# Split operands for the second half of the gate product of layer two, with the norm's weight folded into the split weights

## The chip, the cores and the metric

The kernel runs on one core of one Trainium2 chip. TensorE (PE in the profile) multiplies 128x128 tiles, VectorE (DVE), ScalarE (ACT) and GpSimd (POOL) work on tiles elementwise, SyncE (SP) issues transfers, as ACT does too. The engines run on their own and meet at semaphores. The metric is the time of the whole program on the device in microseconds (us), lower is better.

## The reference

One inference step of a two-layer decoder trunk, over 512 prompt tokens and 8 sample tokens, with a width of 1024. Layer one is a gated linear attention, layer two a stick-breaking attention over shared keys and values, which for the sample tokens also reads 128 pages of a cache. In short, for layer two:

```
h  = h + gla_mixer(rms_norm(h, g_pre[0]))            # layer one
h  = h + sigmoid(rms_norm(h, g_ple[0]) @ w_ple_gate[0]) * (p[0] @ w_ple_up[0])
k, v = split(rms_norm(h, g_kv) @ w_kv)               # shared keys and values
q, g = split(rms_norm(h, g_pre[1]) @ sb_w_in)        # layer two: queries, gate
z  = q . k / sqrt(64) + bias                          # per head, strictly past positions
A[t, s] = sigmoid(z_ts) * prod_{s<j<t} (1 - sigmoid(z_tj))
h  = h + ((A @ v) * silu(g)) @ sb_w_out
h  = h + sigmoid(rms_norm(h, g_ple[1]) @ w_ple_gate[1]) * (p[1] @ w_ple_up[1])
y  = rms_norm(h, g_final)
```

`rms_norm(h, g)` is h times the reciprocal root of its mean square, times the weight g per column. The gate g of layer two and the keys and values are products of the same normalized h; they differ in g alone (`g_pre[1]` for the gate, `g_kv` for keys and values). Outputs are y, the recurrent states and the new keys and values, all in float32.

## The kernel before

**Products.** Tokens lie on the free axis, columns of weights on the partitions. Each product is a phase of jobs; a job is a tile of 128 weight columns, over 8 blocks of 128 rows. From layer two's gate on (phases g1, K, V, wo1, ple1) a job is wide: 520 tokens (512 prompt, 8 sample) in two halves of 260, in two banks of PSUM taken in turns, `pp[m % 2]`. The reciprocal root of the norm comes after the product, when DVE reads the banks (`normed`, L1137), so that the product can start before it is known; the weight g of the norm stands as a column `gcol` and was multiplied into x.

There are two ways to multiply float32. Unsplit phases (wo0, ple0, q1, g1) give PE the float32 words, 16 matmuls a job (L1636). Split phases write each operand as a rounded part hi and a rest lo and add three products, hi·hi, hi·lo and lo·hi: 48 matmuls a job (L1652). For a split job ACT writes the weights' hi (`split_hi`, L671, one cast of 128x1024) and DVE the lo (`split_lo`, L1114, one subtraction of 128x1024); PE waits for the lo. The x of a phase is split once, by `x_hi` on ACT (L680 a cast, L682 with the norm's weight as scale) and `x_lo` on DVE (L1121, or L1123 with the weight).

**Weights.** ACT's queue loads weights in pairs of tiles, 1 MB (`load_pair`, L655): unsplit pairs turn through four buffers, split pairs through two.

**The order around the change.** Each engine's program is written out by hand; what stands there is the order in which it runs. A loop of 24 steps i runs over the jobs of g1 (0 to 7), K (8 to 15) and V (16 to 23). PE does the product of job i; behind step 4 it transposes the sample tokens' scores (L2000), behind step 6 their weights (L2009), and from step 8 on each step adds a product with cache pages of values (L2073). ACT has in step i < 8 a sigmoid of the normalized tile (L709), in steps 4 to 7 two `x_hi` each for keys and values, in step 4 also the eight sigmoids of the sample scores (L969, L970), in step 6 the copies of the sample weights (L975), and from step 7 on the `split_hi` of the next job. DVE has `normed`, the silu product (L1471), in steps 0 to 2 the scores of pages (L1298, L1299), in steps 4 to 7 the `x_lo`, behind step 4 a scan over 2048 columns with a product (L1491, L1493), and from step 7 on the `split_lo` of the next job. A product waits until DVE has read the banks of two jobs before (semaphore `evac`). At quad 8 (step 16, the first value tile) DVE also gathers the rows of the first samples (`sample_rows`: `ob`, L1433, and `frows`), for which PE makes two products (L2084). POOL multiplies some of the cache pages of keys (L621). SP loads the pages into slots (L518).

Of the kernel before, what the change touches and what calls it, by code (L numbers as in the profile page):

```python
# [12 lines left out]
P = 128  # L13
# [35 lines left out]
UNSPLIT = ("wo0", "ple0", "q1", "g1")  # L49

# [3 lines left out]
X_GAIN = (0, GOUT, 16, 8, 32, None, 24)  # L54
# [42 lines left out]
for _p in range(1, NJOBS // 2):  # L97
    _first = PHASES[UNSPLIT[0]][0] // 2
    _native = _first <= _p < PHASES["K"][0] // 2
# [42 lines left out]
def unsplit(job):  # L142
    return phase_of(job) in UNSPLIT

# [71 lines left out]
def build(nc, x_prompt, x_sample, state_gla, cache_k, cache_v, page_table, p_prompt, p_sample,  # L216
# [3 lines left out]
    with ExitStack() as ctx:  # L220
# [123 lines left out]
        w_lo_k0 = at("w_lo_k0", [P, 1024], F32R, off_work)[:]  # L344
# [75 lines left out]
        def split_views(j):  # L420

            lo = w_lo_k0 if j == PHASES["K"][0] else w_lo[j % 2][:]
            return (raw_pair(j // 2)[:, :, P * (j % 2):P * (j % 2) + P],
                    w_hi[j % 2][:].rearrange("p (k n) -> p k n", k=KT), lo.rearrange("p (k n) -> p k n", k=KT))
# [38 lines left out]
        def _(sp):  # L463
# [45 lines left out]
            def load_page(n):  # L509
# [4 lines left out]
                if s == 8 and SLOT_TURN[NSB + n] == 1:  # L514
                    sp.wait_ge(S("sq_summed"), 3 * KT)
                    sp.wait_ge(S("mm"), tiles_through(PHASES["K"][0]))
# [123 lines left out]
        def _(act):  # L640
            own = Steps(act, S("act_steps"))

            def load_pair(p):
# [4 lines left out]
                if (unsplit(2 * p) and p >= whole0 + 4) or (p >= 2 and not unsplit(2 * p) and unsplit(2 * p - 4)):  # L648
                    act.wait_ge(S("mm"), tiles_through(2 * (p - 4) + 1))
                elif PAIR_BUF[p] >= 2:  # L650
# [6 lines left out]
            def split_hi(j):  # L657
# [8 lines left out]
                if j >= 2:  # L666
                    act.wait_ge(S("mm"), tiles_through(PHASES["K"][0] - 3 if unsplit(j - 2) else j - 2))
# [3 lines left out]
                nc.scalar.copy(hi, raw).then_inc(S("w_hi"), 1)  # L671
                if j % 2 == 0 and j and j != PHASES["K"][0]:
                    load_pair(p + 1)
# [233 lines left out]
            def loads_at(j):  # L907
# [3 lines left out]
                if j % 2 == 0 and j // 2 + 3 <= PHASES["K"][0] // 2 + 1:  # L911
                    load_pair(j // 2 + 3)

# [86 lines left out]
            for i in range(24):  # L1000
                j = PHASES["g1"][0] + i
                if i < 8:
                    loads_at(j)
                    sum_page(j)
                    if i == 7:
# [99 lines left out]
        def _(dve):  # L1105
            own = Steps(dve, S("dve_steps"))

            def split_lo(j):
# [5 lines left out]
                nc.vector.tensor_tensor(lo, raw, hi.bitcast(F32), ALU.subtract).then_inc(S("w_split"), 1)  # L1114
# [337 lines left out]
            for i in range(24):  # L1452
# [4 lines left out]
                if i == 7:  # L1457
# [5 lines left out]
                if i < 8:  # L1463
                    normed(j, g1T[:, u, :])
# [714 lines left out]
```

## Time and profile before

| | before |
|---|---|
| median of 3 runs | 894.2 us (889.58 to 895.02) |
| the profiled execution | 887.94 us, span 886.2 us |
| PE busy | 845.2 us, 95% |
| ACT, DVE, POOL busy | 52%, 63%, 31% |
| granted TensorE clock, mean | 0.995 |

The span runs from the first instruction to the last one in the profile; the time of the execution lies around it. Times in rows are microseconds from the span's start. A granted clock of 1.00 is TensorE's full 2.4 GHz, 0.50 is 1.2 GHz. In a timeline a row starts at its first number and lasts its second; xN at its end says that N instructions of the same form follow one another and share the row. Successive instructions on an engine overlap a little, so the distance between starts is shorter than the duration shown.

### The profile page before, as it was taken

The numbers are of one execution on the slowest core, as the hardware profiler recorded it, in microseconds if no ns is written. First come the engines' busy times: TensorE is split into PE (matmuls) and PEld (weight loads), VectorE is DVE, ScalarE is ACT, GpSimd is POOL, SyncE is SP. The second block draws the span as 40 slices with busy tenths as digits, with TensorE's granted clock in tenths as the row PEclk, the third lists the DMA queues.
The fourth block names the chain that finished last, engine by engine and source line by source line (L and its number), as shares of the span: only waits on it lengthen the run. The fifth ranks groups of instructions, "written<-read, shape, count | busy, mean of one in ns | idle before, by whom it ended". The sixth has DMA issues, their size and how long they took to land.

```text
span 886.2 us, 14857 instructions
## 1 busy us (share of the span) xinstructions
PE 845.2 (95%) x5071; PEld 586.2 (66%) x5071; DVE 554.2 (63%) x680; ACT 457.2 (52%) x1534; POOL 279.1 (31%) x150
## 2 busy tenths in 40 slices
PE   5999999989999999999999999999989999999995
PEld 3566667767754444444478877878744444799995
DVE  4545375798847779979995722222277767555553
ACT  5611383237657776768673411212287766534433
POOL 3000000956766998985870000000100000021110
PEclk9999999999999999999999999999999999999997
DMA  9799868656599998979995079988898889221202
GB/s 340 266 399 380 320 223 303 204 171 222 202 323 363 380 309 311 349 288 351 355 338 190 1 265 338 360 322 305 295 345 303 298 286 354 98 97 48 95 1 97
DMA packets 109436, 232.52 MB, mean 262 GB/s; under 512 B 7474, under 2 KB 66553, under 8 KB 109361
## 3 DMA queue, kind: packets, MB, share of 16 engines
q1 hardware_dynamic: 50992, 172.16, 53.3%
q10 hardware_dynamic: 58368, 59.41, 20.0%
q8 instruction: 40, 0.66, 0.3%
q14 instruction: 36, 0.29, 0.1%
HBM read 220.41 MB, written 11.14 MB: 261 GB/s over the span
## 4 chain that ended last, share of the span: by engine, by line
PE 75%; DVE 10%; DMA 5%; ACT 5%; issue 3%; POOL 1%; SPq 1%; ACTq 0%; POOLq 0%; DVEq 0%
PE pp L1652 18%; PE pp L1639 15%; PE pp L1655 12%; PE pp L2073 6%; PE pp L2030 4%; DVE slot L1298 2%; PE pp L2057 2%; PE pp L1616 2%; PE pp L2044 2%; PE pp L1636 2%; PE pp L1667 2%; DMA slot<-in_cache_v_dram 1%; DMA slot<-in_cache_k_dram 1%; DVE w_lo L1114 1%; DMA slot<-in_gla_w_in_dram 1%
## 5 line engine op out<-in xcount | busy, mean ns | idle before, releaser
L621 POOL TENSOR_TENSOR slot<-slot,qb 128x1024 f32<-128x1024 f32 x95 | 248.0, 2641 | 100.5 <-DMA slot<-in_cache_k_dram 63.3
L1299 DVE TENSOR_REDUCE zall<-slot 128x16 f32<-128x1024 f32 x99 | 119.1, 1214 | 18.6 <-POOL slot L621 17.5
L1114 DVE TENSOR_TENSOR w_lo<-w_raw,w_hi 128x1024 fp32r<-128x1024 f32 x57 | 80.3, 1410 | 75.1 <-ACT w_hi L671 75.1
L827 ACT ACTIVATE slot<-slot 128x64 f32<-128x64 f32 x464 | 110.9, 240 | 24.4 <-POOL slot L621 24.3
L671 ACT CAST w_hi<-w_raw 128x1024 fp32r<-128x1024 f32 x58 | 60.5, 1045 | 75.8 <-PE pp L1655 38.8
L827 ACT ACTIVATION_READ_ACCUMULATOR slot<-slot 128x1 f32 x464 | 86.6, 187 | 0.0
L1639 PE MATMUL pp<-xn,w_raw 128*128 128x512 f32 x192 | 84.3, 593 | 0.5 <-ACT xn L682 0.5
L1639 PE MATMUL pp<-xn,w_unsplit 128*128 128x512 f32 x192 | 83.9, 592 | 0.0
L1655 PE MATMUL pp<-xa_hi,w_hi 128*128 128x512 f32 x200 | 81.5, 408 | 1.6 <-DVE w_lo L1114 1.6
L1652 PE MATMUL pp<-xb_hi,w_hi 128*128 128x260 f32 x384 | 79.2, 287 | 1.0 <-DVE w_lo L1114 0.9
L1655 PE MATMUL pp<-xa_hi,w_lo 128*128 128x512 f32 x200 | 78.8, 394 | 0.0
L1655 PE MATMUL pp<-xa_lo,w_hi 128*128 128x512 f32 x200 | 78.6, 393 | 0.0
L1652 PE MATMUL pp<-xb_lo,w_hi 128*128 128x260 f32 x384 | 77.3, 283 | 0.0
L1652 PE MATMUL pp<-xb_hi,w_lo 128*128 128x260 f32 x368 | 74.1, 283 | 0.0
L1298 DVE TENSOR_TENSOR slot<-slot,qb 128x1024 f32<-128x1024 f32 x33 | 70.1, 2126 | 0.0
L1639 PEld LDWEIGHTS pp<-xn,w_unsplit 128*128 128x128 f32 x192 | 36.5, 190 | 44.2 <-issue 44.0
L1639 PEld LDWEIGHTS pp<-xn,w_raw 128*128 128x128 f32 x192 | 36.1, 190 | 44.4 <-issue 43.2
L2073 PE MATMUL pp<-slot,zs 128*32 128x512 f32 x480 | 61.5, 598 | 2.8 <-DVE frows L1442 1.6
L1507 DVE TENSOR_TENSOR_SCAN pcum<-pcum,ones 128x256 f32<-128x256 f32 (+1 forms) x64 | 49.3, 811 | 23.8 <-ACT psig L988 23.8
L1652 PEld LDWEIGHTS pp<-xb_hi,w_hi 128*128 128x128 f32 x384 | 58.8, 188 | 2.8 <-DVE w_lo L1114 1.1
L1652 PEld LDWEIGHTS pp<-xb_lo,w_hi 128*128 128x128 f32 x384 | 59.3, 188 | 0.0
L1652 PEld LDWEIGHTS pp<-xb_hi,w_lo 128*128 128x128 f32 x368 | 56.7, 188 | 0.0
(319 smaller groups left out, 1438.8 us busy)
## 6 DMA issues: line engine op xcount, KB each, us to landing
slot<-in_cache_k_dram SPq DMA_DIRECT2D x128, 512.0 KB, 5.6
slot<-in_cache_v_dram SPq DMA_DIRECT2D x120, 512.0 KB, 5.4
w_raw<-in_gla_w_in_dram ACTq DMA_DIRECT2D x12, 1024.0 KB, 8.4
slot<-in_gla_w_in_dram SPq DMA_DIRECT2D x24, 512.0 KB, 9.7
w_raw<-in_w_kv_dram ACTq DMA_DIRECT2D x8, 1024.0 KB, 10.5
w_raw<-in_w_ple_gate_dram ACTq DMA_DIRECT2D x6, 1024.0 KB, 5.1
s<-in_state_gla_dram SPq DMA_DIRECT2D x1, 4096.0 KB, 25.2
out_dram<-s ACTq DMA_DIRECT2D x4, 1024.0 KB, 9.7
```

The lines of the kernel that those rows point to most:

```text
L621: nc.gpsimd.tensor_tensor(slot[s][:], slot[s][:], qb[:, (n // NPG) % 2, :], ALU.mult).then_inc(S("k_mul_pool"), 1)
L671: nc.scalar.copy(hi, raw).then_inc(S("w_hi"), 1)
L827: ins = nc.scalar.activation(part, part, ACT.Copy, accum_out=zall[:, n % NPG, b * SH + h:b * SH + h + 1])
L1114: nc.vector.tensor_tensor(lo, raw, hi.bitcast(F32), ALU.subtract).then_inc(S("w_split"), 1)
L1298: own.then(nc.vector.tensor_tensor(at, at, qb[:, b % 2, :], ALU.mult))
L1299: nc.vector.tensor_reduce(zall[:, n % NPG, b * SH:(b + 1) * SH], at.rearrange("p (h d) -> p h d", d=HD), AX.X, ALU.add).then_inc(S("k_used ...
L1507: own.did(nc.vector.tensor_tensor_scan(rev, rev, ones[:, 0:1].to_broadcast([P, n]), 1.0, ALU.mult, ALU.mult))
L1639: last = nc.tensor.matmul(bank[banks_of(j)[0]], w[:, k, :], x[:, 0:NP_TOK], start=(k == 0), stop=(k == KT - 1))
L1652: last = nc.tensor.matmul(pp[m % 2][:, t, 0:H2], w[:, k, :], x[:, t * H2:(t + 1) * H2], start=(k == 0 and first), stop=(k == KT - 1 and w ...
L1655: last = nc.tensor.matmul(bank[banks_of(j)[0]], w[:, k, :], x[:, 0:NP_TOK], start=(k == 0 and first), stop=(k == KT - 1 and w is wl))
L2030: last = nc.tensor.matmul(bank[bk][:, c0:c0 + n], qz[i % 4][:, h % 2, q * P:(q + 1) * P], K1T[:, i, 0:n], start=False, stop=True, skip_gro ...
L2073: last = nc.tensor.matmul(pp[3][32 * g:32 * g + 32, t, :], zs[:, c:c + 32], slot[SLOT_OF[e0 + g]][:, t * 512:(t + 1) * 512], start=(j0 == ...
```

## The change

Of the eight tiles of g1 the first four stay unsplit. The last four become split products, like the keys' and values', and use the same split x as these. That x is now the plain h, without a norm's weight; the weight is multiplied into the weights while they are split: ACT's hi becomes eight ACTIVATE of 128x128, each with its column of `gcol` as scale, and DVE's lo eight SCALAR_TENSOR_TENSOR of 128x128. This holds for the four gate tiles and for all 16 tiles of keys and values. The split of x moves from steps 4 to 7 to steps 0 to 3. The transposes of the sample scores move from behind step 4 to behind step 3, ACT's sample sigmoids likewise. Two pairs of gate weights go through the buffers of split pairs, and are loaded later.

```diff
+G_WHOLE = 4
+W_GAIN = {"g1": 8, "K": 32, "V": 32}
-X_GAIN = (0, GOUT, 16, 8, 32, None, 24)
+X_GAIN = (0, GOUT, 16, 8, None, None, 24)
...
 def unsplit(job):
-    return phase_of(job) in UNSPLIT
+    return phase_of(job) in UNSPLIT and job < PHASES["g1"][0] + G_WHOLE
...
+        def w_gain(j, k):
+            g0 = W_GAIN[phase_of(j)] + k
+            return gcol[:, g0:g0 + 1]
...
                 if s == 8 and SLOT_TURN[NSB + n] == 1:
                     sp.wait_ge(S("sq_summed"), 3 * KT)
-                    sp.wait_ge(S("mm"), tiles_through(PHASES["K"][0]))
...
-            def split_hi(j):
+            def split_hi(j, load=True):
...
                 raw, hi, _ = split_views(j)
-                nc.scalar.copy(hi, raw).then_inc(S("w_hi"), 1)
-                if j % 2 == 0 and j and j != PHASES["K"][0]:
+                if phase_of(j) in W_GAIN:
+                    for k in range(KT):
+                        last = nc.scalar.activation(hi[:, k, :], raw[:, k, :], ACT.Copy, scale=w_gain(j, k))
+                    last.then_inc(S("w_hi"), 1)
+                else:
+                    nc.scalar.copy(hi, raw).then_inc(S("w_hi"), 1)
+                if load and j % 2 == 0 and j:
                     load_pair(p + 1)
...
                 if i < 8:
                     loads_at(j)
                     sum_page(j)
+                    if i == 3:
+                        split_hi(j + 1, load=False)
+                        split_hi(j + 2)
                     if i == 7:
                         split_hi(j + 1)
                     act.wait_ge(S("evac"), tiles_through(j))
                     if i >= 2:
                         act.wait_ge(S("silu"), i - 1)
                     sigmoid_tile(16 + i, g1T[:, i, :], work[:, 2 + i % 2, :])
-                    if i >= 4:
-                        x_hi(4 * KT + 2 * i - 8, hT[:, 2 * i - 8, :])
-                        x_hi(4 * KT + 2 * i - 7, hT[:, 2 * i - 7, :])
-                    if i == 4:
+                    if i < 4:
+                        x_hi(4 * KT + 2 * i, hT[:, 2 * i, :])
+                        x_hi(4 * KT + 2 * i + 1, hT[:, 2 * i + 1, :])
+                    if i == 3:
+                        load_pair((j + 3) // 2)
                         for g in range(4):
                             sample_sigmoids(g)
+                    if i in (4, 5):
+                        split_hi(j + 2)
...
                 raw, hi, lo = split_views(j)
-                nc.vector.tensor_tensor(lo, raw, hi.bitcast(F32), ALU.subtract).then_inc(S("w_split"), 1)
+                if phase_of(j) in W_GAIN:
+                    for k in range(KT):
+                        last = nc.vector.scalar_tensor_tensor(lo[:, k, :], raw[:, k, :], w_gain(j, k), hi[:, k, :].bitcast(F32),
+                                                              ALU.mult, ALU.subtract)
+                    last.then_inc(S("w_split"), 1)
+                else:
+                    nc.vector.tensor_tensor(lo, raw, hi.bitcast(F32), ALU.subtract).then_inc(S("w_split"), 1)
...
-                if i == 7:
+                if i in (3, 7):
                     split_lo(j + 1)
...
                     normed(j, g1T[:, u, :])
+                    if i == 5:
+                        split_lo(j + 2)
                     if i < 3:
                         score_pages(j)
-                    if i >= 4:
-                        x_lo(4 * KT + 2 * i - 8, hT[:, 2 * i - 8, :])
-                        x_lo(4 * KT + 2 * i - 7, hT[:, 2 * i - 7, :])
+                    if i < 4:
+                        x_lo(4 * KT + 2 * i, hT[:, 2 * i, :])
+                        x_lo(4 * KT + 2 * i + 1, hT[:, 2 * i + 1, :])
                     dve.wait_ge(S("sigm"), 16 + u + 1)
                     nc.vector.tensor_tensor(g1T[:, u, :], g1T[:, u, :], work[:, 2 + u % 2, :], ALU.mult).then_inc(S("silu"), 1)
+                    if i in (3, 4):
+                        split_lo(j + 2)
...
             for i in range(24):
-                product(PHASES["g1"][0] + i, (4 if i >= 8 else 3) * KT, wait_x=(i == 8))
-                if i == 4:
+                product(PHASES["g1"][0] + i, (4 if i >= G_WHOLE else 3) * KT, wait_x=(i == G_WHOLE))
+                if i == 3:
                     for g in range(4):
                         sample_scores_back(g)
```

In the changed kernel line numbers are higher: `normed` is L1162 (L1137), the silu product L1498 (L1471), the sigmoid L720 (L709), `x_hi` L691, `x_lo` L1146, the pieces of `split_hi` L679 and of `split_lo` L1135.

The first place is DVE from the scores of the last page of step 1 on to step 3. In brackets stand the semaphores that an instruction waits for; `w_lo_53` and `w_lo_54` are the two buffers of the lo, first for tiles 4 and 5 of g1. Before:

```order
L1299 TENSOR_REDUCE zall<-slot_89 128x16 [waits dve_steps]
L1471 TENSOR_TENSOR g1T<-g1T,work 128x520 [waits sigm]
L1137 TENSOR_TENSOR g1T<-pp,rstd 128x520 [waits mm]
L1471 TENSOR_TENSOR g1T<-g1T,work 128x520 [waits sigm]
L1137 TENSOR_TENSOR g1T<-pp,rstd 128x520 [waits mm]
L1471 TENSOR_TENSOR g1T<-g1T,work 128x520 [waits sigm]
```

And now:

```order
L1146 TENSOR_TENSOR xb_lo<-hT,xb_hi 128x520 [waits x_hi] x2
L1498 TENSOR_TENSOR g1T<-g1T,work 128x520 [waits sigm]
L1162 TENSOR_TENSOR g1T<-pp,rstd 128x520 [waits mm]
L1146 TENSOR_TENSOR xb_lo<-hT,xb_hi 128x520 [waits x_hi] x2
L1498 TENSOR_TENSOR g1T<-g1T,work 128x520 [waits sigm]
L1135 SCALAR_TENSOR_TENSOR w_lo_53<-w_raw,gcol,w_hi_51 128x128 [waits w_hi]
L1135 SCALAR_TENSOR_TENSOR w_lo_53<-w_raw,gcol,w_hi_51 128x128 x7
L1162 TENSOR_TENSOR g1T<-pp,rstd 128x520 [waits mm]
L1146 TENSOR_TENSOR xb_lo<-hT,xb_hi 128x520 [waits x_hi] x2
L1498 TENSOR_TENSOR g1T<-g1T,work 128x520 [waits sigm]
L1135 SCALAR_TENSOR_TENSOR w_lo_54<-w_raw,gcol,w_hi_52 128x128 [waits w_hi]
L1135 SCALAR_TENSOR_TENSOR w_lo_54<-w_raw,gcol,w_hi_52 128x128 x7
```

Two `x_lo` stand ahead of each silu product, the lo of tile 4 ahead of the normalization of tile 3, and the lo of tile 5 behind it.

The second place is ACT in steps 1 to 4. Before:

```order
L709 ACTIVATE work<-g1T 128x520 [waits evac]
L655 DMA w_raw<-in_w_kv_dram 128x8x256 [waits mm]
L709 ACTIVATE work<-g1T 128x520 [waits silu,evac] x2
L655 DMA w_raw<-in_w_kv_dram 128x8x256 [waits mm]
L709 ACTIVATE work<-g1T 128x520 [waits silu,evac]
L682 ACTIVATE xb_hi<-hT,gcol 128x520 x2
L969 ACTIVATE scum<-pp,nbiascol 128x512 [waits z_t]
```

And now:

```order
L720 ACTIVATE work<-g1T 128x520 [waits evac]
L691 CAST xb_hi<-hT 128x520 x2
L661 DMA w_raw<-in_sb_w_in_dram 128x8x256 [waits mm]
L720 ACTIVATE work<-g1T 128x520 [waits silu,evac]
L691 CAST xb_hi<-hT 128x520 x2
L679 ACTIVATE w_hi_51<-w_raw,gcol 128x128 [waits mm,w_in1]
L679 ACTIVATE w_hi_51<-w_raw,gcol 128x128 x7
L679 ACTIVATE w_hi_52<-w_raw,gcol 128x128 [waits mm,w_in1]
L679 ACTIVATE w_hi_52<-w_raw,gcol 128x128 x7
L720 ACTIVATE work<-g1T 128x520 [waits silu,evac]
L691 CAST xb_hi<-hT 128x520 x2
L661 DMA w_raw<-in_sb_w_in_dram 128x8x256 [waits mm]
```

The pairs that are loaded here are now gate weights, and the hi of tiles 4 and 5 stand between the sigmoids of tiles 2 and 3.

The third place is DVE around the scan. Before:

```order
L1137 TENSOR_TENSOR g1T<-pp,rstd 128x520 [waits mm]
L1123 SCALAR_TENSOR_TENSOR xb_lo<-hT,gcol,xb_hi 128x520 [waits x_hi] x2
L1471 TENSOR_TENSOR g1T<-g1T,work 128x520 [waits sigm]
L1489 MEMSET scum 128x1
L1491 SCALAR_TENSOR_TENSOR scum<-scum,ones 128x2048 [waits s1_sig]
L1493 TENSOR_TENSOR ssig<-ssig,scum 128x2048 [waits dve_steps]
L1137 TENSOR_TENSOR g1T<-pp,rstd 128x520 [waits mm]
L1123 SCALAR_TENSOR_TENSOR xb_lo<-hT,gcol,xb_hi 128x520 [waits x_hi] x2
L1471 TENSOR_TENSOR g1T<-g1T,work 128x520 [waits sigm]
L1137 TENSOR_TENSOR g1T<-pp,rstd 128x520 [waits mm]
```

And now:

```order
L1498 TENSOR_TENSOR g1T<-g1T,work 128x520 [waits sigm]
L1135 SCALAR_TENSOR_TENSOR w_lo_53<-w_raw,gcol,w_hi_51 128x128 [waits w_hi]
L1135 SCALAR_TENSOR_TENSOR w_lo_53<-w_raw,gcol,w_hi_51 128x128 x7
L1518 MEMSET scum 128x1
L1520 SCALAR_TENSOR_TENSOR scum<-scum,ones 128x2048 [waits s1_sig]
L1522 TENSOR_TENSOR ssig<-ssig,scum 128x2048 [waits dve_steps]
L1162 TENSOR_TENSOR g1T<-pp,rstd 128x520 [waits mm]
L1135 SCALAR_TENSOR_TENSOR w_lo_54<-w_raw,gcol,w_hi_52 128x128 [waits w_hi]
L1135 SCALAR_TENSOR_TENSOR w_lo_54<-w_raw,gcol,w_hi_52 128x128 x7
L1498 TENSOR_TENSOR g1T<-g1T,work 128x520 [waits sigm]
L1162 TENSOR_TENSOR g1T<-pp,rstd 128x520 [waits mm]
```

The lo of tile 6 now stands ahead of the scan and the lo of tile 7 behind the normalization of tile 5, where the `x_lo` were.

## Rows read from the trace of the kernel before

**Rows 1.** The page's first part: busy us, share of the span, instructions.

```profile
PE 845.2 (95%) x5071; PEld 586.2 (66%) x5071; DVE 554.2 (63%) x680; ACT 457.2 (52%) x1534; POOL 279.1 (31%) x150
```

**Rows 2.** The chain of waits: start, duration, what ran.

```profile
504.71 6.03 PE pp L1652 x48
...
761.63 34.82 PE pp L1652 x288
```

**Rows 3.** PE's timeline at the gate: start, duration, instructions [idle before].

```profile
465.73 7.25 PE L1636 MATMUL pp<-xn,w_raw 128*128 128x260 f32 x32 [1.28 <-DVE g1T L1137]
...
479.83 1.91 PE L2000 MATMUL pp<-ident,zall 128*128 128x128 f32 x16
481.58 14.19 PE L1636 MATMUL pp<-xn,w_unsplit 128*128 128x260 f32 x64
```

**Rows 4.** DVE's timeline, same stretch.

```profile
463.37 1.60 DVE L1471 TENSOR_TENSOR g1T<-g1T,work 128x520 f32<-128x520 f32 x1
464.90 0.69 DVE L1137 TENSOR_TENSOR g1T<-pp,rstd 128x520 f32<-128x520 f32 x1
...
467.23 1.22 DVE L1299 TENSOR_REDUCE zall<-slot 128x16 f32<-128x1024 f32 x1 [0.52 <-POOL slot L621]
...
470.75 0.69 DVE L1471 TENSOR_TENSOR g1T<-g1T,work 128x520 f32<-128x520 f32 x1
...
487.29 4.42 DVE L1491 TENSOR_TENSOR_SCAN scum<-scum,ones 128x2048 f32<-128x2048 f32 x1 [3.18 <-ACT ssig L970]
491.75 2.29 DVE L1493 TENSOR_TENSOR ssig<-ssig,scum 128x2048 f32<-128x2048 f32 x1
```

**Rows 5.** POOL's timeline, 456 to 480.

```profile
458.10 9.09 POOL L621 TENSOR_TENSOR slot<-slot,qb 128x1024 f32<-128x1024 f32 x3 [4.39 <-DMA slot<-in_cache_k_dram]
```

**Rows 6.** Groups by line: busy us, mean ns | idle before.

```profile
L1209 DVE SCALAR_TENSOR_TENSOR s<-s,deS,pp 128x256 f32<-128x256 f32 x32 | 12.9, 474 | 7.7 <-PE pp L1802 7.7
```

**Rows 7.** Timelines of ACT and DVE: operations with a scale column, casts.

```profile
239.39 0.91 ACT L862 ACTIVATE qT<-qT,orstd 128x256 f32<-128x256 f32 x2
241.32 2.56 ACT L682 ACTIVATE xn<-gT,gcol 128x512 f32<-128x512 f32 x4 [0.21 <-issue]
482.06 1.43 DVE L1123 SCALAR_TENSOR_TENSOR xb_lo<-hT,gcol,xb_hi 128x520 fp32r<-128x520 f32 x2 [1.32 <-ACT xb_hi L682]
760.06 4.32 ACT L680 CAST xb_hi<-g1T 128x520 fp32r<-128x520 f32 x8 [4.62 <-DVE g1T L1450]
```

**Rows 8.** ACT's timeline at the gate.

```profile
472.08 0.64 ACT L709 ACTIVATE work<-g1T 128x520 f32<-128x520 f32 x1 [5.83 <-DVE g1T L1137]
482.55 0.66 ACT L969 ACTIVATE scum<-pp,nbiascol 128x512 f32<-128x512 f32 x1
...
500.44 2.02 ACT L975 COPY zs<-pp 128x512 f32<-128x512 f32 x4
```

**Rows 9.** Weight pairs' transfers, issued at 465.63, 474.10, and 434.61 with 450.19.

```profile
DMA to landing us min/median/max: 7.0/7.0/7.0
...
DMA to landing us min/median/max: 5.5/5.5/5.5
...
DMA to landing us min/median/max: 9.3/9.3/9.3
```

**Rows 10.** Timelines of ACT, DVE and PE at the first value tile.

```profile
572.75 1.05 ACT L671 CAST w_hi<-w_raw 128x1024 fp32r<-128x1024 f32 x1 [0.51 <-ACT sqacc L953]
573.83 1.23 DVE L1114 TENSOR_TENSOR w_lo<-w_raw,w_hi 128x1024 fp32r<-128x1024 f32 x1 [4.17 <-ACT w_hi L671]
574.97 1.22 DVE L1433 TENSOR_TENSOR ob<-pp,hmask 128x1024 f32<-128x1024 f32 x1
577.18 0.64 PE L2084 MATMUL pp<-ob,smask 128*32 128x256 f32 x8
578.46 1.92 PE L2073 MATMUL pp<-slot,zs 128*32 128x512 f32 x16 [0.65 <-DVE frows L1444]
```

**Rows 11.** Stretches at the end: length, busy PE, PEld, DVE, ACT, POOL, granted clock, DMA.

```profile
878.00:882.00 4.00, 0.00 (x0) 0.00 (x0) 2.29 (x5) 2.36 (x3) 0.00 (x0) 0.50 0.52 211
```

More of the change, by code:

```diff
@@ L98 @@
     _first = PHASES[UNSPLIT[0]][0] // 2
-    _native = _first <= _p < PHASES["K"][0] // 2
+    _native = _first <= _p < (PHASES["g1"][0] + G_WHOLE) // 2
     PAIR_BUF[_p] = (1, 0, 2, 3)[(_p - _first) % 4] if _native else _p % 2
@@ L343, in build @@
         slot += [at(f"slot{4 + i}", [P, D], F32, off_slots + (1 + i) % 4 * D * 4) for i in range(4)]
-        w_lo_k0 = at("w_lo_k0", [P, 1024], F32R, off_work)[:]
         slot.append(work[:, 0:2, :].rearrange("p a b -> p (a b)")[:, 0:D])
@@ L420, in split_views @@
         def split_views(j):
-            lo = w_lo_k0 if j == PHASES["K"][0] else w_lo[j % 2][:]
             return (raw_pair(j // 2)[:, :, P * (j % 2):P * (j % 2) + P],
-                    w_hi[j % 2][:].rearrange("p (k n) -> p k n", k=KT), lo.rearrange("p (k n) -> p k n", k=KT))
+                    w_hi[j % 2][:].rearrange("p (k n) -> p k n", k=KT), w_lo[j % 2][:].rearrange("p (k n) -> p k n", k=KT))
+        def w_gain(j, k):
+            g0 = W_GAIN[phase_of(j)] + k
+            return gcol[:, g0:g0 + 1]
         def tokens_of(x_set):
@@ L647, in load_pair @@
                 whole0 = PHASES[UNSPLIT[0]][0] // 2
-                if (unsplit(2 * p) and p >= whole0 + 4) or (p >= 2 and not unsplit(2 * p) and unsplit(2 * p - 4)):
+                if unsplit(2 * p) and p >= whole0 + 4:
                     act.wait_ge(S("mm"), tiles_through(2 * (p - 4) + 1))
+                elif p >= 2 and not unsplit(2 * p) and unsplit(2 * p - 4):
+                    act.wait_ge(S("mm"), tiles_through(2 * (p - 2) + 1))
                 elif PAIR_BUF[p] >= 2:
@@ L666, in split_hi @@
                 if j >= 2:
-                    act.wait_ge(S("mm"), tiles_through(PHASES["K"][0] - 3 if unsplit(j - 2) else j - 2))
+                    act.wait_ge(S("mm"), last_tile("q1") if unsplit(j - 2) else tiles_through(j - 2))
                 if j == 3:
@@ L910, in loads_at @@
                     load_pair(j // 2 + 2)
-                if j % 2 == 0 and j // 2 + 3 <= PHASES["K"][0] // 2 + 1:
+                if j % 2 == 0 and unsplit(j + 6):
                     load_pair(j // 2 + 3)
+                if j == PHASES["g1"][0] + G_WHOLE - 2:
+                    load_pair(j // 2 + 1)
             for u in range(8):
```

## The prediction

> **What bounds the kernel now.** I read the page's table of engines first: TensorE (PE) is busy 845.2 us of the 886.2 us span, 95%, and nothing else is near it [rows 1]. So a microsecond taken from PE's products is worth one, and so is any microsecond for which PE is made to wait. Next the chain of waits, around layer two's gate (g1): it runs over PE's products and the small operations between them, and the first key product starts at 504.71 [rows 2]. That start is my yardstick, because everything behind it repeats shifted. Then the timelines of PE, DVE and ACT between 455 and 515, because the change gives DVE and ACT new work there that PE will wait for. The profiled run took 887.9 us, which is 0.7% under the median of 894.2; I make the sum against the profiled run and add the same 6.3 at the end.
>
> **What is saved.** An unsplit g1 tile takes 7.1 us of PE (two in 14.19), a split one 5.80 (six in 34.82, 48 matmuls each) [rows 2, 3]. Four tiles become split: 4 x 1.3 = 5.2 us less PE work, and that is the whole possible gain, since keys and values were split already.
>
> **What it adds.** Each split needs a hi (ACT) and a lo (DVE), in sequence, before PE may start the tile. The wide forms cost 1.05 and 1.23 us [rows 10]. With the gain folded in, each becomes eight operations of 128 columns. No row shows one. An ACTIVATE with a column as its scale follows its neighbour after 0.41 us at 256 columns and 0.62 at 512 [rows 7], on a line 0.31 at 128: h = 2.55 us for eight. A SCALAR_TENSOR_TENSOR takes 0.40 at 256 columns (12.9 over 32) and 0.7 at 520 (1.43 for two) [rows 6, 7], on a line 0.27: l = 2.2 for eight. Bounds: no less than the wide forms, 2.28 for both; no more than eight of the 256-column price, 6.5. I take the lines, because the fixed part is paid eight times and these rows are of the same forms. Together 4.75 where the wide pair took 2.28.
>
> **The replay of g1.** Five things follow on the clock of before.
>
> 1. The x operands move. The two x_lo of tile pair (0,1) now stand on DVE ahead of the silu at 463.37 and the normed tile at 464.90, which product 3 waits for. Alone they are 2 x 0.62 = 1.24 us. But POOL is multiplying pages until 467.19 (458.10 + 9.09 [rows 5]), and the silu in that place took 1.60 us where the next took 0.69 [rows 4]. So from 1.24 up to 3.8 (DVE and POOL taking turns, one POOL page of 3.0 us in between); I take the middle, 2.4. The Trainium skill, page "SBUF — State Buffer", section "Who interferes with whom", says that a DVE instruction with two SBUF inputs and a GpSimd instruction that reads SBUF exclude each other for the whole instruction; by it the turns would be strict and the term 3.8, the sum 1.4 higher. The 1.60 against 0.69 speaks for it. Product 3 starts at 465.73 + 2.4 = 468.1, ends at 475.2, and the transposes of the scores, moved up behind it, take 1.75 (479.83 to 481.58 [rows 3]): PE is free at 477.0.
>
> 2. Tile 4 is late. On ACT the sigmoid of tile 2 was at 472.08 [rows 8]. It comes 2.4 later for the shift, 1.24 later for the x_lo of (2,3) ahead of it, less 0.5 of idleness absorbed (the 0.52 before 467.23 [rows 4]): 475.2. Behind it stand the two x_hi of (4,5), at 0.53 each (4.32 for 8 [rows 7]), so the hi starts at 476.8, ends at 479.35, and the lo at 481.5. PE waits 477.0 to 481.5: **4.5 us**. The weights' DMA is hidden: ACT's queue reaches it behind tile 1's sigmoid, by this replay at about 469.1, and it lands 5.5 to 7.0 us later [rows 9], by 476.1. The x_lo of (6,7) come at 484.5, before PE's seventh weight block of the tile at 485.8.
>
> 3. Tiles 5 and 6. Tile 5's lo ends at 487.3, as tile 4 does (481.5 + 5.8): no wait. Then 493.1. ACT has x_hi (6,7) behind it until 483.85, eight sample sigmoids (482.55 [rows 8] until the scan that waits for them at 487.29 [rows 4], 4.7 us) until 488.5, a sigmoid, the hi until 491.6; DVE the lo until 493.75: wait **0.6**. Tile 6 runs until 499.55. Its pair of weights, issued at 483.3 on an empty queue, lands after 5.5, at 488.8, under the 489.0 at which ACT wants it: a cover of 0.2 us only.
>
> 4. Tile 7. DVE's 2048-column scan and its product take 6.7 us (4.42 + 2.29 [rows 4]) and now stand behind tile 6's lo: 493.75 to 500.4. The weights' transposes wait 0.85 for that and take 1.75: PE is free at 502.2. DVE normalizes tile 5 only after the scan (501.0), ACT takes its sigmoid (501.65), only then tile 7's hi (504.2), then the lo (506.4): wait **4.2**. Tile 7 ends at 512.2.
>
> 5. The first key tile. Behind tile 7's lo DVE has a silu and a normed tile (507.6), ACT a sigmoid and four copies of 2.0 us together [rows 8], 510.1; hi 512.65, lo 514.8: wait **2.6**. So 514.8 where it was 504.71: **+10.1 us**. Check: 2.4 of late start, and waits of 4.5 + 0.6 + 0.85 + 4.2 + 2.6, make 15.2, less the 5.2 saved, is 10 (the rest is rounding).
>
> **Keys and values.** All 16 tiles carry the dearer split, but PE has 5.8 us of product and 1.9 of page work per tile, and the splits run one tile ahead: 2.5 us more fit, with one exception. At the first value tile DVE makes the next tile's lo right before the `ob` that PE's features wait for. There hi starts at 572.75; with h and l the lo ends at 577.5 and `ob` (1.2 us) at 578.7, while PE wants it at 577.18 and its page work at 578.46 already waits for DVE [rows 10]: **+1.5**. SyncE loses a wait for a slot, which no row shows as binding: nothing. The gate's weight loads, taken off the end of q1, leave the queue emptier there; PE waited for none of them: nothing.
>
> **Sum:** 10.1 + 1.5 = +11.6 us, 899.5 against the profiled run, about **906** against the median.
>
> **Rivals.**
> - Cheap narrow operations. If eight pieces cost little more than the wide form (2.28 for both), the replay gives only +0.8 to +5 at the first key tile, and the value tile's term is gone: 895 to 899. For it: 128 columns lie outside the sizes between which my lines are drawn. Against: 256 columns cost 0.41 and 0.40, far over half of the price of twice the columns, so a fixed part is there.
> - The clock. In the two waits of over 4 us PE does nothing. At the span's end, where it did nothing, the granted clock read 0.50, the 1.2 GHz level [rows 11]. If it falls in such a wait and stays down for a product, that product doubles: +5.8, 912. Against: no wait inside the kernel is that long, so none shows it. The Trainium skill, page "TensorE: Matmul & The Clock Gate", section "HAM oscillation — how this bites in real kernels", warns of idle gaps on the engine for this reason, and by it this rival is the rule.
> - Late weights. A pair loaded while the page queue was full took 9.3 us to land [rows 9]. At that price both late pairs add: tile 4 1.6, tile 6 3.6, together about +5, 911.
> - The other side: not slower. If the splits were ready when PE is, only the saving is left, -5 us, 889. It decides at one point: tile 4's lo must end by 477.0 instead of 481.5, and tile 7's by 502.2 instead of 506.4. This needs ACT and DVE to reach these splits about 4 us earlier than their order of work allows; both engines run strictly in their written order here, so I see no way but a much smaller shift in point 1 together with cheap pieces.
>
> That the split is not made is excluded by the order of the instructions, where the pieces stand.
>
> **The numbers.** My forecast (waits as replayed) 0.62, its own range 900 to 911 from the bounds of point 1 and some 15% on the pieces' prices. Cheap pieces 0.18, the clock 0.08, late weights 0.05, the other side 0.07. The range 897 to 912 leaves out the other side, the lower half of the cheap pieces and the upper end of clock and weights: 0.2. About 1%, 8.9 us, is what a measurement of this kernel can tell from no change. Slower by more than that is over 903.1: most of the forecast (0.48), the clock and the late weights, 0.60. Within it: the rest of the forecast, cheap pieces and most of the other side, 0.37. Faster by over 1% would need more than the whole saving: 0.03.
>
> **What will show it.** In the changed trace: the first key product about 10 us later; PE idle before tiles 4 and 7 by about 4 us each, ended by DVE's lo; 128-column pieces of about 0.31 on ACT and 0.27 on DVE; the split g1 products at 5.8; the granted clock at 1.0 behind the waits; 1.5 us more at the first value tile. The prediction is wrong if the pieces come at half these prices, if the first x_lo pair shifts product 3 by little, or if a weight pair's landing ends one of the waits.

## The result

The changed kernel takes 900.3 us (median of nine runs, 898.4 to 904.1) against 892.3 us before (889.3 to 897.0): ratio 1.0097, interval 1.0076 to 1.0117. It is slower by 0.97%, some 8 to 9 us. The forecast was 906 (897 to 912), +11.6 us; the time lies inside, at the low edge of the likeliest case's own range (900 to 911). How much of that was luck is told below.

The first part of the page after:

```profile
PE 847.2 (94%) x5135; PEld 589.2 (66%) x5135; DVE 577.3 (64%) x824; ACT 488.1 (54%) x1678; POOL 281.0 (31%) x150
```

ACT has 31 us more work than in [rows 1], DVE 23, but PE 2 us more, although four of its tiles became shorter. Where PE's time went stands in its timeline at the gate (start, duration, instructions, in brackets the idle time before and what ended it):

```profile
467.37 8.79 PE L1665 MATMUL pp<-xn,w_raw 128*128 128x260 f32 x32 [3.06 <-DVE g1T L1162]
476.00 1.91 PE L2029 MATMUL pp<-ident,zall 128*128 128x128 f32 x16
480.63 0.74 PE L1681 MATMUL pp<-xb_hi,w_hi 128*128 128x260 f32 x2 [2.72 <-DVE w_lo L1135]
...
494.22 0.51 PE L1681 MATMUL pp<-xb_hi,w_hi 128*128 128x260 f32 x2 [0.26 <-DVE w_lo L1135]
...
500.89 1.97 PE L2038 MATMUL pp<-ident,ssig 128*128 128x128 f32 x16 [0.64 <-DVE ssig L1522]
506.73 0.51 PE L1681 MATMUL pp<-xb_hi,w_hi 128*128 128x260 f32 x2 [3.87 <-DVE w_lo L1135]
...
515.10 0.51 PE L1681 MATMUL pp<-xb_hi,w_hi 128*128 128x260 f32 x2 [0.83 <-DVE w_lo L1135]
```

Tiles 4, 6, 7 and the first key tile each wait for DVE's lo, the weights' transposes for the scan: 8.3 us of waits behind product 3. In [rows 3] the transposes and the products follow each other without one. The first key tile starts at 515.10; in [rows 2] it was 504.71. Seen from product 3's start it is 47.7 us instead of 39.0. The chain of waits (start, duration, what) now runs through the pieces and the scan, and over PE only between them:

```profile
478.39 2.20 DVE w_lo L1135 x8
480.59 0.04 issue
480.63 7.57 PE pp L1681 x48
...
491.98 2.19 DVE w_lo L1135 x8
494.16 4.36 DVE scum L1520
...
504.48 2.19 DVE w_lo L1135 x8
...
512.85 2.20 DVE w_lo L1135 x8
515.05 0.04 issue
515.10 6.03 PE pp L1681 x48
```

One row there the forecast had only as a rival: tile 4's product takes 7.57 us, where the first key tile's, of the same 48 matmuls, takes 6.03. The stretches say why (length, busy PE, PEld, DVE, ACT, POOL, granted clock, DMA share and GB/s):

```profile
467.40:470.40 3.00, 3.00 (x7) 2.43 (x8) 3.00 (x3) 1.53 (x3) 0.00 (x0) 0.50 0.61 165
...
477.90:480.60 2.70, 0.01 (x1) 0.00 (x0) 2.21 (x9) 2.70 (x10) 0.00 (x0) 1.00 0.00 0
480.70:483.90 3.20, 3.20 (x15) 3.20 (x16) 1.98 (x4) 2.68 (x5) 0.00 (x0) 0.51 0.36 96
...
508.20:511.20 3.00, 3.00 (x16) 3.00 (x15) 0.70 (x1) 3.00 (x8) 0.00 (x0) 0.50 0.39 100
```

Behind each of the three longer waits PE works for some 3 us at 1.2 GHz, behind the third (3.87 us, ahead of tile 7) after 1.3 us at full clock. Product 3 (8.79 us for 7.25), tiles 4 and 7 and a page product further on lose some 6 us by it; so PE's busy time did not fall by the 5.2 us saved. The second place of loss is the first value tile, in the timelines of DVE and PE that answer to [rows 10]:

```profile
587.31 1.21 DVE L1458 TENSOR_TENSOR ob<-pp,hmask 128x1024 f32<-128x1024 f32 x1
...
588.58 0.64 PE L2113 MATMUL pp<-ob,smask 128*32 128x256 f32 x8 [1.38 <-DVE ob L1458]
589.85 3.60 PE L2102 MATMUL pp<-slot,zs 128*32 128x512 f32 x16 [0.64 <-DVE frows L1469]
```

PE now waits 1.38 us for `ob`, and in this profile the page product behind it (the product with cache pages of values) takes 3.60 us instead of 1.92.

### The profile page after: what moved, and what is told of

Same layout as the page of the kernel before. It is cut to its first block, busy times and chain, and to the rows that moved or that the text cites. A ratio compares the mean times of both kernels' runs of the same rounds, so it can differ in the third digit from the quotient of the medians.

```text
span 898.6 us, 15276 instructions
## 1 busy us (share of the span) xinstructions
PE 847.2 (94%) x5135; PEld 589.2 (66%) x5135; DVE 577.3 (64%) x824; ACT 488.1 (54%) x1678; POOL 281.0 (31%) x150
## 4 chain that ended last, share of the span: by engine, by line
PE 72%; DVE 11%; DMA 6%; ACT 5%; issue 3%; POOL 1%; SPq 1%; ACTq 0%; POOLq 0%; DVEq 0%
PE pp L1681 20%; PE pp L1668 14%; PE pp L1684 10%; PE pp L2102 6%; PE pp L2059 4%; DVE slot L1323 2%; PE pp L2086 2%; PE pp L1645 2%; DMA w_raw<-in_gla_w_in_dram 2%; PE pp L2073 2%; PE pp L1696 2%; DVE w_lo L1139 1%; ACT w_hi L679 1%; DVE w_lo L1135 1%; DVE zall L1324 1%
## 5 line engine op out<-in xcount | busy, mean ns | idle before, releaser
L1681 PE MATMUL pp<-xb_hi,w_hi 128*128 128x260 f32 x448 | 93.7, 291 | 8.6 <-DVE w_lo L1135 7.7
L1135 DVE SCALAR_TENSOR_TENSOR w_lo<-w_raw,gcol,w_hi 128x128 fp32r<-128x128 f32 x160 | 43.8, 345 | 84.6 <-ACT w_hi L679 84.6
L1681 PE MATMUL pp<-xb_hi,w_lo 128*128 128x260 f32 x448 | 91.4, 286 | 0.0
L1681 PE MATMUL pp<-xb_lo,w_hi 128*128 128x260 f32 x448 | 91.2, 286 | 0.0
L682 ACT CAST w_hi<-w_raw 128x1024 fp32r<-128x1024 f32 x42 | 43.7, 1043 | 68.9 <-PE pp L1684 39.1
L1139 DVE TENSOR_TENSOR w_lo<-w_raw,w_hi 128x1024 fp32r<-128x1024 f32 x42 | 64.3, 1534 | 20.4 <-ACT w_hi L682 20.4
L1681 PEld LDWEIGHTS pp<-xb_hi,w_hi 128*128 128x128 f32 x448 | 70.0, 192 | 10.8 <-DVE w_lo L1135 8.6
L1681 PEld LDWEIGHTS pp<-xb_lo,w_hi 128*128 128x128 f32 x448 | 70.5, 192 | 0.0
L1681 PEld LDWEIGHTS pp<-xb_hi,w_lo 128*128 128x128 f32 x448 | 70.1, 191 | 0.0
```

The source lines that it names most:

```text
L1135: last = nc.vector.scalar_tensor_tensor(lo[:, k, :], raw[:, k, :], w_gain(j, k), hi[:, k, :].bitcast(F32), ALU.mult, ALU.subtract)
L1681: last = nc.tensor.matmul(pp[m % 2][:, t, 0:H2], w[:, k, :], x[:, t * H2:(t + 1) * H2], start=(k == 0 and first), stop=(k == KT - 1 and w ...
```

## The experiments

My theory: what is lost is the pieces' extra time wherever a split stands on the path, because of where hi and lo stand in ACT's and DVE's order, and PE's clock takes more behind the waits. The rivals: the order alone, the folding at keys and values alone, the shift of product 3 by `x_lo`, or a loss without a place. In the table "from product 3" is the time from the start of the gate's product 3 to the first product with value pages, right behind the first key tile: it leaves out what the run did ahead of the gate. The profiled execution is one of those behind the median. Each ratio is to runs of before beside it.

| kernel | median us | ratio to before (interval) | product 3 at | from product 3 |
|---|---|---|---|---|
| before, and again (e10) | 892.3, 892.9 | 1, 1.0016 (0.9992 to 1.0041) | 465.73, 470.94 | 44.95, 44.95 |
| changed, and again as control | 900.3, 900.6 | 1.0097 (1.0076 to 1.0117), 1.0103 (1.0068 to 1.0138) | 467.37, 469.56 | 53.69, 54.65 |
| wide splits (e1) | 888.5 | 0.9966 (0.9945 to 0.9987) | 469.33 | 43.58 |
| folding alone (e2) | 896.6 | 1.0056 (1.0034 to 1.0079) | 465.55 | 48.25 |
| ob first (e3), and again | 899.5, 897.8 | 1.0092 (1.0057 to 1.0126), 1.0069 (1.0041 to 1.0097) | 466.28, 468.96 | 53.64, 52.18 |
| waits filled, first try (e4) | 904.1 | 1.0144 (1.0109 to 1.0178) | 469.36 | 54.59 |
| waits filled, half as much (e4b) | 900.7 | 1.0079 (1.0046 to 1.0112) | 469.34 | 53.82 |
| new order (e5) | 885.8 | 0.9926 (0.99 to 0.9953) | 465.62 | 43.09 |
| new order, quotient (e6) | 887.4 | 0.993 (0.9903 to 0.9958) | 466.57 | 43.87 |
| order behind tile 4 (e7) | 894.3 | 1.002 (1.0 to 1.0039) | 469.16 | 47.91 |
| x_lo behind tile 1 (e8) | 899.9 | 1.0102 (1.0068 to 1.0136) | 466.13 | 54.82 |

**Wide splits in the changed kernel.**

```diff
-W_GAIN = {"g1": 8, "K": 32, "V": 32}
+W_GAIN = {}
```

> The changed kernel with wide splits again: one cast and one subtraction of 128x1024 per tile, so the norm's weights are left out of the gate's second half, of keys and of values. Theory 1 (what is lost is the pieces' extra 2.4 us per tile wherever a split stands on the path, four times at the gate and once at the first value tile): tile 4 starts at about 478.4 instead of 480.6, tile 7 waits 1.8 instead of 3.9, the first key tile starts at about 505.6 instead of 515.1, no wait for ob at the first value tile; about 12 us less than the changed kernel's profile, 0.0% to +0.3% against the kernel before. Rival (the order of work alone makes PE wait, the pieces are a small part): the first key tile no sooner than 512, at least +0.6%.

This kernel leaves out the norm's weights in these tiles, so its outputs are not the program's; it serves to measure time alone. The loss is gone, and more than expected: 0.34% faster than before, where 0 to 0.3% slower was the theory's range. From product 3 it takes 10 us less than the changed kernel, 1.4 less than before. Its timeline of PE still has the late product 3 at half clock, and almost no wait at tile 7:

```profile
469.33 10.25 PE L1665 MATMUL pp<-xn,w_raw 128*128 128x260 f32 x32 [3.81 <-DVE g1T L1162]
...
500.92 0.51 PE L1681 MATMUL pp<-xb_hi,w_hi 128*128 128x260 f32 x2 [0.53 <-DVE w_lo L1139]
```

So with wide splits the split gate is a gain even in the change's order; the rival of the order alone falls.

**Folding alone, in the kernel before.**

```diff
-X_GAIN = (0, GOUT, 16, 8, 32, None, 24)
+X_GAIN = (0, GOUT, 16, 8, None, None, 24)
+W_GAIN = {"K": 32, "V": 32}
```

(and the pieces of `split_hi` and `split_lo` as in the change.)

> The kernel before, all gate tiles unsplit, with one part of the change alone: the keys' and values' weight folded into the split weights by pieces. Theory 1: the first key tile starts 2.3 us later (its split is on the path), the first value tile loses 1.0 to 2.7 us more: +3.5 to +5 us, +0.4% to +0.55%. Rival A (the splits of keys and values are hidden): 0. Rival B (the pieces in the 16 key and value tiles are the whole loss, the gate's order nothing): +0.9%.

+0.56%, 5 us, at the upper edge of what was expected: the first key tile waits 1.95 us and the product with `ob` at the first value tile 1.38.

```profile
507.83 0.51 PE L1669 MATMUL pp<-xb_hi,w_hi 128*128 128x260 f32 x2 [1.95 <-DVE w_lo_k L1127]
...
582.42 0.64 PE L2101 MATMUL pp<-ob,smask 128*32 128x256 f32 x8 [1.38 <-DVE ob L1450]
```

By the medians more than half of the change's loss needs no split gate at all; at the other key and value tiles PE waits for no piece. In this profile product 3 too waited 3.02 us and took 8.78, at half clock, though nothing was changed ahead of it: of the 3.3 us that it is behind the kernel before from product 3 on (48.25 against 44.95), 1.5 are that and 1.8 the key tile's wait.

**`ob` ahead of the next lo.**

```diff
+                if done is not None:
+                    sample_rows(done)
                 if 8 <= i < 23:
                     split_lo(j + 1)
...
-                if done is not None:
-                    sample_rows(done)
```

> The changed kernel with one swap on DVE: at the first value tile ob goes ahead of the next tile's lo. Theory 1 with the clock (the wait of 1.4 us for ob also leaves PE at half clock for the product that follows, 3.6 us instead of 1.9): 2.4 to 2.7 us less than the changed kernel, about +0.7% against before. Theory without the clock: 1.0 us less. Rival (that place is hidden): no difference.

The time (+0.92%) did not part it from the changed kernel. I ran it again beside a control, the changed kernel itself.

> The swap of ob and the next lo at the first value tile again, beside the control on the same chip, since the times of its first run did not part it from the changed kernel while its trace showed 2.9 us less behind the first value tile. Theory 1: 2.5 to 3 us less than the control (0.3%). Rival (given back later): the trace again earlier behind that tile, the end no sooner, no difference in time.

> The changed kernel itself once more, as the control for the two beside it: +0.97% against before, within 0.2; product 3 and the first key tile within 2 us of where its first profile has them.

Beside the control it is 2.75 us less by the medians, 1.0069 against 1.0103. The PE rows of the control and then of this kernel:

```profile
592.01 0.64 PE L2113 MATMUL pp<-ob,smask 128*32 128x256 f32 x8 [1.38 <-DVE ob L1458]
```

```profile
588.45 0.64 PE L2113 MATMUL pp<-ob,smask 128*32 128x256 f32 x8
589.79 1.93 PE L2102 MATMUL pp<-slot,zs 128*32 128x512 f32 x16 [0.71 <-DVE frows L1469]
```

The wait is gone. Its nine times (897.05 to 898.95) and the control's six (898.93 to 902.87) hardly touch, so the difference is there; what it is made of is not shown. In these two profiles 2.5 of the 2.9 us between them, from product 3 to the end, lie at the gate (52.18 against 54.65), which the swap does not touch: there tile 4 ran at full clock in this kernel and at half clock in the control. From the first page product to the one with `ob` it is only 0.5 us less (67.31 against 67.80), since this run waited 1.1 us for pages of values on the way.

**PE kept busy in its waits.**

```diff
+            FILL = {3: 6, 4: 8, 7: 7}
...
+                for _ in range(FILL[i]):
+                    nc.tensor.matmul(dst, ident[:], hT[:, 0, 0:H2], start=True, stop=True, skip_group_check=True)
```

The first try had twice these counts:

> The changed kernel, with PE kept busy in three of its waits at the gate by products whose results are not used (12 ahead of tile 3, 16 ahead of tile 4, 15 ahead of tile 7, 0.22 us each). Clock theory (PE's clock falls in these waits and tile 4's product at half clock is on the path, those of tiles 3 and 7 are hidden behind ACT and DVE): granted clock 1.00 throughout, tile 4 in 5.8 instead of 7.6, the first key tile 1.5 us sooner, 0.15% less than the changed kernel. Rival (the half clock is hidden everywhere): clock 1.00, no time won. Rival (all three slow products count): 5 us less.

I had sized it wrongly: each of these float32 products is two matmuls, 0.45 us, so PE came 4 us late to tile 4 (484.9) and the kernel took 904.1 us. It showed the clock at 1.00 throughout, nothing of what the clock costs. With half as many:

> The fill of PE's waits again, with half as many products (each took 0.45 us in the run before, not 0.22, and PE arrived 4 us late): 6 ahead of tile 3, 8 ahead of tile 4, 7 ahead of tile 7, their results unused. Clock theory: granted clock 1.00 throughout the gate, tile 4 in 5.8 instead of 7.6 us, the first key tile about 1.5 us sooner than in the changed kernel (515.1), +0.8% against before. Rival 1 (the half clock is hidden behind ACT and DVE): first key tile at 515 still, +0.95%. Rival 2 (all slow products count): 5 us sooner, +0.4%.

Its stretches of the filled wait and of tile 4, columns as above:

```profile
478.20:482.00 3.80, 3.65 (x18) 2.83 (x16) 2.72 (x8) 3.80 (x14) 0.00 (x0) 1.00 0.03 13
482.80:488.50 5.70, 5.70 (x48) 5.70 (x48) 4.48 (x12) 5.18 (x10) 0.00 (x0) 1.00 0.59 184
```

Tile 4 runs at full clock again, and from product 3's start the first key tile comes 46.35 us later instead of 47.73: 1.4 of the 1.5 expected. Two profiles without a fill bear it out. In the repeat of `ob` first tile 4 ran at full clock by itself, and the key tile came after 46.28 us; in the control tile 4's product took 8.5 us, and it came after 48.77. But with the fill the key tile now waits 2.35 us, unfilled, its own product falls to half clock, and the first page product is where it was; the time (1.0079, its interval over both) shows no gain that I could claim. So at the gate tile 4's half clock takes about 1.4 us (2.5 in the control), and at tile 7 it cost nothing: with tile 7 at full clock the key tile waited the longer.

**The order behind tile 4.**

```diff
-                    if i == 7:
-                        split_hi(j + 1)
+                    if 4 <= i < 7:
+                        split_hi(j + 2)
                     act.wait_ge(S("evac"), tiles_through(j))
...
-                    if i in (4, 5):
-                        split_hi(j + 2)
...
-                if i in (3, 7):
+                if i == 3:
                     split_lo(j + 1)
...
-                    if i == 5:
+                    if i in (5, 6):
                         split_lo(j + 2)
```

> The changed kernel with the order mended behind tile 4 alone: the hi of tiles 6, 7 and of the first key tile ahead of a sigmoid, the lo of the first key tile right behind tile 6's normalization. Theory 1: tile 4 as in the changed kernel (480.6), tile 7 waits about 0.9 instead of 3.9, the first key tile waits nothing and starts at about 509.4 instead of 515.1: 5.7 us less than the changed kernel, +0.3% against before. Rival (the waits only move to the next tile): under 2 us less.

```profile
505.33 0.51 PE L1679 MATMUL pp<-xb_hi,w_hi 128*128 128x260 f32 x2 [0.74 <-DVE w_lo L1133]
```

This is tile 7: its wait is 0.74, the key tile follows at once, and from product 3 the gate is 5.8 us shorter than in the changed kernel, 6 us by the medians. The waits did not move on. What is left against before, +0.2%, is at the edge of what can be told from none.

**The whole order.** ACT takes `x_hi` of (2) to (7) and the hi of tiles 4 and 5 in step 1; DVE is written out step by step:

```diff
+                if i == 0:
+                    normed(j0, g1T[:, 0, :])
+                    score_pages(j0)
+                    normed(j0 + 1, g1T[:, 1, :])
+                    gate_silu(0)
+                elif i == 1:
+                    score_pages(j0 + 1)
+                    gate_x(0, 1)
+                    normed(j0 + 2, g1T[:, 2, :])
+                    split_lo(j0 + 4)
+                    gate_x(2, 3, 4, 5, 6, 7)
+                elif i == 2:
+                    score_pages(j0 + 2)
+                    normed(j0 + 3, g1T[:, 3, :])
+                    split_lo(j0 + 5)
+                    gate_silu(1)
+                    gate_silu(2)
...
```

(behind it as in the kernel above, and `ob` first.)

> The changed kernel's arithmetic, with ACT's and DVE's orders written anew for the gate: tile 1 normalized ahead of tile 0's silu and the x_lo; the pair of tiles 4 and 5 loaded one step sooner; all hi ahead of the sigmoid that stood before them; each lo right behind the normalization it needs; ob ahead of the first value tile's lo. Theory 1 (the loss is the pieces standing in a queue on the path, so an order that makes them early hides them): tile 4 starts without a long wait at 474 to 476, tile 7 waits about 1, the first key tile at 501 to 503, 2 to 4 us sooner than the kernel before, 12 to 14 sooner than the changed one: -0.2% to -0.45%. Rival (DVE has no room: pages, x_lo and pieces fill it whatever the order): first key tile at 508 or later, above +0.2%.

```profile
465.62 7.25 PE L1697 MATMUL pp<-xn,w_raw 128*128 128x260 f32 x32 [1.70 <-DVE g1T L1160]
...
481.08 0.51 PE L1713 MATMUL pp<-xb_hi,w_hi 128*128 128x260 f32 x2 [0.34 <-DVE w_lo L1133]
494.28 1.97 PE L2070 MATMUL pp<-ident,ssig 128*128 128x128 f32 x16 [1.25 <-DVE ssig L1554]
496.99 0.51 PE L1713 MATMUL pp<-xb_hi,w_hi 128*128 128x260 f32 x2 [0.74 <-DVE w_lo L1133]
```

The rows are product 3, tile 5, the weights' transposes and tile 7. No wait over 1.7 us is left here, product 3 takes its 7.25 at full clock, and tile 4 starts without a wait of its own. With the same pieces, the same arithmetic, it is 0.74% faster than the kernel before, the best version of this study, and more than was expected (0.2% to 0.45%). From product 3 it wins 1.9 us against before, to the end of the run 2.6 (417.7 us against 420.5 and 420.2); the ratio says more (4 to 9 us). The rest would lie ahead of product 3, and no run places it.

**The pieces at the gate alone.** The x of keys and values has its weight again and wide splits; the gate's four tiles are split with the quotient of the two weights.

```diff
-W_GAIN = {"g1": 8, "K": 32, "V": 32}
+W_GAIN = {"g1": 8}
...
+                    nc.vector.reciprocal(gcol[:, 0:8], gcol[:, 32:40]).then_inc(S("g_ratio"), 1)
+                    dve.wait_ge(S("g_ratio"), 1)
+                    nc.vector.tensor_tensor(gcol[:, 8:16], gcol[:, 8:16], gcol[:, 0:8], ALU.mult).then_inc(S("g_ratio"), 1)
```

> As e5_order, but the keys' and values' weight goes back into x, with wide splits for their 16 tiles; only the four gate tiles are split in pieces, with the quotient of the two weights. Theory 1: the pieces at the 16 key and value tiles are hidden once ob goes first and the first key tile's split is early, so the time is that of e5_order within 1 us. Rival (the pieces cost time all along the key and value tiles): 2 us or more less than e5_order.

0.993 against 0.9926: the pieces of the 16 key and value tiles cost nothing that can be measured once they are early. By the medians this kernel is even 1.6 us the slower, more than the 1 us expected; the rival wanted the opposite.

**`x_lo` behind tile 1's normalization.**

```diff
-                    if i < 4:
-                        x_lo(4 * KT + 2 * i, hT[:, 2 * i, :])
-                        x_lo(4 * KT + 2 * i + 1, hT[:, 2 * i + 1, :])
+                    if 1 <= i < 4:
+                        for k in range(2 * i if i > 1 else 0, 2 * i + 2):
+                            x_lo(4 * KT + k, hT[:, k, :])
```

> The changed kernel with the x_lo of (0,1) moved on DVE from ahead of tile 1's normalization to behind the page scores after it. If the shift of product 3 is what makes the gate late (as the prediction's point 1 had it): product 3 at 465.6 as in the kernel before, and all behind it sooner by 1 to 2.4 us, -0.1 to -0.25% against the control. Rival (DVE's sum of work up to tile 4's lo sets the gate, so product 3 may start sooner and wait longer ahead of tile 4): product 3 sooner, the first key tile within 0.7 us of the control, no difference in time.

```profile
466.13 8.94 PE L1665 MATMUL pp<-xn,w_raw 128*128 128x260 f32 x32 [2.26 <-DVE g1T L1162]
480.62 0.80 PE L1681 MATMUL pp<-xb_hi,w_hi 128*128 128x260 f32 x2 [3.80 <-DVE w_lo L1135]
```

Product 3 starts sooner than in both profiles of the changed kernel, and tile 4 waits longer; tile 4 itself starts at 480.62 as it did at 480.63. The time is the control's. The rival holds: DVE's sum of work up to tile 4's lo sets the gate, not the start of product 3. The other profiles agree: with `x_lo` where the change has it (changed, control, `ob` first twice, e7), tile 4 starts 13.26 to 13.27 us behind product 3, whether product 3 took 7.25 us or 10.22.

**The kernel before, once more.**

> The kernel before, profiled once more. The first profile of it (887.9 us) lies under all nine of its timed runs beside the changed kernel (889.3 to 897.0). Theory: what moves from run to run is when DVE, sharing its page work with POOL, normalizes tile 1, so product 3 starts in this profile later than 465.7, by up to 4 us as in the five profiles with x_lo ahead, and the span grows with it to 888 to 891. Rival: product 3 starts at 465.6 to 466 again and the difference between a profile and the median comes from elsewhere.

```profile
470.94 7.25 PE L1636 MATMUL pp<-xn,w_raw 128*128 128x260 f32 x32 [1.86 <-DVE g1T L1137]
...
509.92 0.51 PE L1652 MATMUL pp<-xb_hi,w_hi 128*128 128x260 f32 x2 [0.18 <-DVE w_lo_k L1114]
```

The expected place holds, its cause does not: product 3 is 5.2 us later than in [rows 3], but the gate's first product was already 6 us later (447.88 against 441.89), so the difference arose ahead of the gate. From product 3 to the first page product the two profiles agree to 0.01 us. The execution took 892.9 us, which is its median.

## Why the prediction was right, and where not

- **The saving, and the price of the pieces: right.** A split product takes 5.8 us where the clock is full. The pieces, in the timelines of ACT and DVE of the changed kernel:

```profile
489.51 2.44 ACT L679 ACTIVATE w_hi<-w_raw,gcol 128x128 fp32r<-128x128 f32 x8
...
491.98 2.19 DVE L1135 SCALAR_TENSOR_TENSOR w_lo<-w_raw,gcol,w_hi 128x128 fp32r<-128x128 f32 x8 [1.64 <-ACT w_hi L679]
```

  2.44 and 2.19 against 2.55 and 2.2, from lines drawn through wider forms. The cheap-pieces rival is out. So is late weights: the hi of tiles 4 and 6 started at 475.92 and 489.51, right behind the operation ahead of them on ACT, and no wait at the gate ended with a pair's landing.
- **The mechanism from product 3 on: right.** The four splits on the path stood where the replay had them: waits of 2.7, 0.3, 0.6, 3.9 and 0.8 us where it had 4.5, 0.6, 0.85, 4.2 and 2.6. The first is shorter mainly because product 3, at half clock, ran 1.5 us longer into it. From product 3 to tile 4 the replay had 13.4 us, the profile has 13.3. Wide splits (e1) and the whole new order (e5) take the loss away, the order behind tile 4 (e7) most of it.
- **Point 1, the shift of product 3: wrong.** I put 2.4 us on the path and called a small shift a sign that the prediction is wrong; this step failed. The profile has 1.6, the control 3.8, and the unchanged kernel moves by 5.2 itself (e10). Taking it out leaves the time as it was (e8). The contention was there: the first pair of `x_lo` took 2.20 us, a later one 1.30. The first operation of that pair took 1.59 us, until 465.39, while POOL's page ran until 464.84 (455.88 + 8.96); the second took 0.69.

```profile
463.80 2.20 DVE L1146 TENSOR_TENSOR xb_lo<-hT,xb_hi 128x520 fp32r<-128x520 f32 x2
...
471.78 1.30 DVE L1146 TENSOR_TENSOR xb_lo<-hT,xb_hi 128x520 fp32r<-128x520 f32 x2
```

  That is the exclusion of which the Trainium skill tells ("SBUF — State Buffer", "Who interferes with whom"), and the trace agrees; the 3.8 of strict turns did not come, since the page under way was POOL's last.
- **The granted clock: wrong.** I said that it would be 1.00 behind the waits and gave its fall 0.08. It read 0.50 behind three of them, and tile 4's product took 1.5 us longer. That carried through to the key tile: 47.7 us from product 3 where the replay had 514.8 - 468.1 = 46.7. The rival's price, a whole product doubled (5.8 us), was too high: the clock came back after some 3 us, and the slow product of tile 7 (506.73 to 514.27) only filled time in which the key tile would have waited, 0.8 us instead of 2.6. The waits, once filled, kept the clock at 1.00 (e4b). The Trainium skill's warning of idle gaps ("TensorE: Matmul & The Clock Gate", "HAM oscillation — how this bites in real kernels") is borne out here, behind each of these waits, but not behind the control's 3.49 us (shown at the end).
- **The first value tile: right.** 1.38 us of wait against 1.5. The swap removes it. The slow page product behind it in the first profile was not in the sum.
- **The total: near, by errors that offset each other.** From the start of product 3 to the last instruction the two profiles of before took 420.5 and 420.2 us, the two of the changed kernel 431.2 and 431.1: +10.9. The replay had +7.7 to the key tile and +1.5 at the value tile, +9.2; the clock makes up most of the difference. By the ratios the whole run grew by only 8.7 and 9.2 us. So, if executions without a profile take as long behind product 3 (an estimate from these spans), the changed kernel reaches product 3 some 2 us sooner than before, where point 1 had it 2.4 us later. Why it is sooner no run here isolates.
- **The step from profile to median: the base was 1.9 us too high.** 894.2 was the median of three runs, that of nine is 892.3. Of the 5.7 us between 906 and 900.3 this is a third, the rest is a cost of 8.0 instead of 11.6. That the sum against the profile, 899.5, met the changed kernel's profiled run (900.33) was chance: the first profile of before was early, by 5 to 6 us ahead of the gate (e10). That 900.3 lies in the forecast's own range is in part luck too.

## What to carry to other kernels

When a split is cut into pieces, price the pieces from the fixed part of nearby forms, and count only those that stand on the path: here four at the gate and one at the value tile, of 20. Before giving up such a change, reorder: the same pieces in another order turned +1% into -0.7%. And measure a stretch from a start inside it, not from the run's beginning, since what happens ahead of it varies by more than the effect.

## What the runs showed of the hardware

In the wait ahead of tile 4 of the changed kernel the granted clock read 1.00, and 0.51 when PE worked again. It did not always change with the restart: ahead of tile 7 it read 1.00 in the wait and for 1.2 us of work, then 0.50; in the control's wait of 4.27 us ahead of tile 4 it fell inside the wait (0.85 on the mean). It fell at waits of 2.26 and 2.68 us (e8, e7), 2.72 and 3.06 (the changed kernel) and 3.81 (e1), but not at 1.70 and 1.91 (e5, e6), nor at the control's 3.49 ahead of product 3:

```profile
469.60:476.80 7.20, 7.20 (x34) 6.23 (x35) 6.86 (x8) 1.80 (x4) 0.00 (x0) 1.00 0.86 297
```

Behind the same 1.38 us wait at the value tile it read 0.51 in the changed kernel's profile and 1.00 in the control's. What decides it these runs do not tell. In a forecast, a new wait of PE in a busy stretch had better be priced with a slow product behind it as a case of its own (here 1.5 to 3.0 us: 7.57 for 6.03 at tile 4, 10.25 for 7.25 at product 3 of e1), and that price left out where the next product is hidden.
